# First norms of a decoder trunk: three of eight chunks of x go through GpSimd and ScalarE instead of VectorE

**Trace summary.** The page is one execution under the profiler, slowest core; times in us unless marked ns, Lnnn a source line. Parts: engine busy times, 40 slices in busy tenths (PEclk is TensorE's granted clock), DMA queues, the critical chain, the costliest instruction groups (busy, mean ns, idle before and its releaser), DMA issues.

```text
span 2130.6 us, 38291 instructions; the slowest of 8 cores (2120.8 to 2130.6 us)
## 1 busy us (share of the span) xinstructions
PE 2031.0 (95%) x12692; PEld 1028.2 (48%) x12692; DVE 1053.2 (49%) x1744; ACT 823.8 (39%) x1488; POOL 760.6 (36%) x683
## 2 busy tenths in 40 slices
PE   5889999999999999999979999999999999999997
PEld 2456665444444444444445666644444444444443
DVE  5745585334444444333586646743443533444437
ACT  4477855424223111111336786552242311111124
POOL 3514462423423333333244435434242333333330
PEclk9999999999999999999999999999999999999998
DMA  8110015634431222222232112264444122222214
GB/s 224 31 32 17 18 20 156 133 63 85 78 75 31 40 40 40 40 40 40 95 100 36 26 18 35 70 183 78 75 75 73 33 36 38 40 40 40 40 21 158
DMA packets 21788, 133.90 MB, mean 63 GB/s; under 512 B 2504, under 2 KB 4680, under 8 KB 14352
## 3 DMA queue, kind: packets, MB, share of 16 engines
q0 software_dynamic: 12816, 85.99, 22.6%
q1 hardware_dynamic: 8784, 45.47, 6.2%
HBM read 200.65 MB, written 16.78 MB: 102 GB/s over the span
## 4 chain that ended last, share of the span: by engine, by line
PE 83%; DVE 8%; issue 5%; ACT 2%; DMA 1%; POOL 1%; DVEq 0%; SPq 0%; ACTq 0%; POOLq 0%
PE ps L1121 20%; PE ps L1130 19%; PE ps L1092 15%; PE ps L1112 5%; PE ps L961 4%; PE ps L1103 4%; PE ps L1029 4%; PE ps L986 4%; PE ps L1070 2%; DVE hT L1217 1%; PE ps L936 1%; PE ps L972 1%; DVE tmpA L1233 1%; DVE xT_sb L1244 1%; DVE xT_sb L1327 1%
## 5 line engine op out<-in xcount | busy, mean ns | idle before, releaser
L1327 DVE TENSOR_TENSOR xT_sb<-ps,xT_sb 128x512 f32<-128x512 f32 (+1 forms) x584 | 397.9, 683 | 522.7 <-PE ps L1130 393.1
L1393 POOL TENSOR_TENSOR oT<-oT 128x512 bf16<-128x512 bf16 x256 | 270.9, 1059 | 630.1 <-ACT oT L1204 630.0
L1130 PE MATMUL ps<-oT,wr 128*128 128x512 bf16 (+1 forms) x2080 | 462.5, 377 | 13.1 <-DVE xT_sb L1327 13.1
L1121 PE MATMUL ps<-hT,wr 128*128 128x512 bf16 x2048 | 455.1, 379 | 1.3 <-DVE hT L1217 1.3
L1204 ACT ACTIVATE oT<-ps 128x512 bf16<-128x512 f32 x256 | 153.0, 598 | 660.3 <-PE ps L1121 654.4
L1185 ACT ACTIVATE xT_sb<-ps 128x512 bf16<-128x512 f32 (+1 forms) x624 | 326.8, 547 | 185.7 <-PE ps L1021 46.7
L1092 PE MATMUL ps<-hT,wr 128*128 128x512 bf16 x1536 | 363.1, 379 | 0.5 <-ACT xT_sb L1165 0.4
L1130 PEld LDWEIGHTS ps<-oT,wr 128*128 128x128 bf16 x2080 | 202.3, 98 | 258.7 <-issue 26.6
L1121 PEld LDWEIGHTS ps<-hT,wr 128*128 128x128 bf16 x2048 | 200.3, 98 | 242.0 <-issue 2.4
L961 PE MATMUL ps<-hT,wr 128*128 128x512 bf16 x768 | 220.8, 394 | 17.3 <-DVE hT L1217 9.6
L1092 PEld LDWEIGHTS ps<-hT,wr 128*128 128x128 bf16 x1536 | 149.7, 98 | 180.4 <-issue 2.9
(11 more groups left out here) (110 smaller groups left out, 1997.3 us busy)
## 6 DMA issues: line engine op xcount, KB each, us to landing
wr<-wstream POOLq DMA_DIRECT2D x42, 1024.0 KB, 8.6
wr<-wstream POOLq DMA_DIRECT2D x32, 960.0 KB, 8.1
wr<-wstream POOLq DMA_DIRECT2D x11, 768.0 KB, 7.1
xT_sb<-xT SPq DMA_DIRECT2D x16, 512.0 KB, 18.4
xT_sb<-xT SPq DMA_DIRECT2D x4, 2048.0 KB, 13.0
xspill<-xT_sb SPq DMA_DIRECT2D x4, 2048.0 KB, 7.2
xT_sb<-xspill SPq DMA_DIRECT2D x4, 2048.0 KB, 12.5
outT<-xT_sb SPq DMA_DIRECT2D x12, 512.0 KB, 2.6
```

Of the source, the lines that this page charges most:

```text
L1121: m = e.matmul(banks[s["bank"]][:, :], lhsT=wU[:, kc, s["j"] * 128:(s["j"] + 1) * 128], rhs=hT[:, kc, s["tt"] * 512:(s["tt"] + 1) * 512], ...
L1130: m = e.matmul(banks[s["bank"]][:, 0:s["n"]], lhsT=wD[:, jj, s["co"] * 128:(s["co"] + 1) * 128], rhs=uT[s["ui"]][:, jj, s["off"]:s["off"] ...
L1327: e.tensor_tensor(out=dst, in0=banks[s["bank"]][:, 0:n], in1=dst, op=ALU.add).then_inc(sem["x"], C.up("x", i))
L1393: e.tensor_tensor(out=uT[s["ui"]][:, s["j"], :], in0=r, in1=r, op=ALU.mult).then_inc(sem["u"], C.up("u", i))
```

**Timings so far.**

| what | value |
|---|---|
| median of the runs | 2130.1 us |
| the profiled execution | 2132.11 us, span 2130.6 us on core 1 |
| spans of the cores | 2120.8 to 2130.6 us |
| busy over the span | PE 95%, DVE 49%, ACT 39%, POOL 36% |
| PE busy, in tenths, of the first four fortieths of the span (53 us each) | 5, 8, 8, 9 |
| DVE busy in the same four | 5, 7, 4, 5 |
| PE busy from 0 to 17 / 17 to 33 / 33 to 40 / 40 to 50 / 50 to 75 us | 4.42 / 11.01 / 1.72 / 8.43 / 18.85 us |
| granted clock of PE in those five | 1.00 / 1.00 / 0.76 / 0.83 / 0.80 |
| DMA share in those five | 0.72 to 1.03 / 1.02 / 1.05 / 0.67 / 0.00 |

**Reference program.**

```python
def rms_norm(x, g):
    xf = x.astype(jnp.float32)
    y = xf * lax.rsqrt(jnp.mean(xf * xf, axis=-1, keepdims=True) + RMS_EPS)
    return (y * g.astype(jnp.float32)).astype(x.dtype)

def hybrid_layer(x, mem, pos, g_mix, w_in, ...):
    h = rms_norm(x, g_mix)
    z = h @ w_in          # q/k/v of 6 dilated-window heads, q/k/v of 6 MoBA heads, q of 4 memory heads, 3 gates
    ...                   # three attention branches, gated, summed, projected: y
    x = x + y @ w_o
    x = x + jnp.square(jax.nn.relu(rms_norm(x, g_mlp) @ w_up)) @ w_down
    return x
```

**Modification.** In layer 0's first norm, chunks 2, 4 and 6 of each tile are multiplied by the inverse root on POOL, in place in x, and then scaled by the gain and written to hT in bf16 by ACT. DVE makes chunks 0, 1, 3, 5 and 7 as before. In the plan the three multiplies of a tile stand together, ahead of its first `hmul`; the ACT steps stand in the order of the chunks. All other norms are as before. What waits for h now waits for DVE's and ACT's last chunk up to the one it needs.

```diff
@@ -118,6 +118,19 @@
     return ap.rearrange("p (r i) -> p r i", r=d)
 
 
+FIRST = (0, "x", 0)
+VIA_POOL = (2, 4, 6)
+
+
+def h_points(ver, tt, c):
+
+    if ver != FIRST:
+        return (("h", (ver, tt, c)),)
+    points = (("h", (ver, tt, max(k for k in range(c + 1) if k not in VIA_POOL))),)
+    via = [k for k in VIA_POOL if k <= c]
+    return points + ((("hp", (ver, tt, via[-1])),) if via else ())
+
+
 class Counts:
 
 
@@ -285,6 +298,15 @@
         r = add("rstd", bank=b, n=n, at=("stat", s["id"]), tb=tb, free=free)
         bank_left[b] = (("ln", r["id"]),)
         yield
+        if ver == FIRST:
+
+            for c in VIA_POOL:
+                add("xrstd", c=c, tt=tt, r=r["id"], tb=tb)
+            for c in range(8):
+                add("hscale" if c in VIA_POOL else "hmul", src=src, l=l, c=c, tt=tt, n=n, g=gidx, r=r["id"], tb=tb, ver=ver, over=over)
+                yield
+            left["tmpB"][tb] = h_points(ver, tt, 7)
+            return
         for c in range(8):
             if final:
                 s = add("out", c=c, tt=tt, r=r["id"], tb=tb, off=off, n=n)
@@ -591,7 +613,7 @@
             wu = w_next(l, T_UNIT)
             add("aug", l=l, which="set0", over=())
 
-        freed = {tt: (("h", (hv, tt, 7)),) + ((("xst%d" % tt, l),) if l else ()) for tt in range(NT)}
+        freed = {tt: h_points(hv, tt, 7) + ((("xst%d" % tt, l),) if l else ()) for tt in range(NT)}
         add("aug", l=l, which="mq", over=freed[0])
         add("aug", l=l, which="set1", over=freed[1])
 
@@ -837,9 +859,9 @@
 
 
 PE_SEMS = ("stat", "mk", "mv", "qk", "v", "score", "pv", "route", "bt", "qm", "gate", "mixp", "wo", "up", "down", "turn")
-ACT_SEMS = ("warm", "sqr", "ln", "rstd", "mk0", "mvt", "vt", "exp", "aln", "aexp", "qa", "qm0", "sig", "relu", "ocp")
+ACT_SEMS = ("hp", "warm", "sqr", "ln", "rstd", "mk0", "mvt", "vt", "exp", "aln", "aexp", "qa", "qm0", "sig", "relu", "ocp")
 DVE_SEMS = ( "h", "mk1", "shuf", "cosm", "qk1", "acc", "fin", "afin", "kmr", "kmb", "gsb", "top", "pick", "qm1", "prod", "x", "outmul", "frec")
-POOL_SEMS = ("eps", "ropefill", "own0", "own", "ones0", "kmb0", "vmones", "bt0", "vones", "sinm", "qk0", "y1", "y", "u")
+POOL_SEMS = ("xrstd", "eps", "ropefill", "own0", "own", "ones0", "kmb0", "vmones", "bt0", "vones", "sinm", "qk0", "y1", "y", "u")
 DMA_SEMS = ("w0v", "cb", "gcol", "memload", "rope", "kmz", "stored", "aug_set0", "aug_set1", "aug_mq", "augz1", "augz2")
 
 
@@ -956,7 +978,7 @@
                     if s["kc"] == 0:
                         w.wait_ge("w%d" % (s["wi"] % NSLOT), s["wi"])
                         w.all_of(s["bfree"])
-                    w.wait_ge("h", ((s["l"], "x", 0), s["tt"], s["kc"] + 1))
+                    w.all_of(h_points((s["l"], "x", 0), s["tt"], s["kc"] + 1))
                     for kc in (s["kc"], s["kc"] + 1):
                         m = e.matmul(banks[s["bank"]][:, :], lhsT=wv[:, kc, s["which"] * 128:(s["which"] + 1) * 128],
                                      rhs=hT[:, kc, s["tt"] * 512:(s["tt"] + 1) * 512], start=kc == 0, stop=kc == 7, skip_group_check=True)
@@ -980,7 +1002,7 @@
                         w.wait_ge("w%d" % (s["wi"] % NSLOT), s["wi"])
                         if s["wi"] == 0:
                             w.wait_ge("w0v", 0)
-                        w.wait_ge("h", ((s["l"], "x", 0), s["htt"], 7))
+                        w.all_of(h_points((s["l"], "x", 0), s["htt"], 7))
                         w.all_of(s["bfree"])
                     for kc in range(8):
                         m = e.matmul(banks[s["bank"]][:, ti * 128:(ti + 1) * 128], lhsT=hT[:, kc, s["tok"]], rhs=wv[:, kc, :],
@@ -1150,6 +1172,12 @@
                     e.activation(out=b, in_=banks[s["bank"]][:, 0:s["n"]], func=AF.Ln, bias=eps[:]).then_inc(sem["ln"], C.up("ln", i))
                     w.wait_ge("ln", i)
                     e.activation(out=b, in_=b, func=AF.Exp, scale=-0.5).then_inc(sem["rstd"], C.up("rstd", i))
+                elif k == "hscale":
+                    c, tt = s["c"], s["tt"]
+                    w.wait_ge("gcol", 0)
+                    w.wait_ge("xrstd", (tt, c))
+                    e.activation(out=hT[:, c, tt * 512:(tt + 1) * 512], in_=src_of(s), func=AF.Copy, scale=gcol[:, s["g"] * 8 + c:s["g"] * 8 + c + 1]).then_inc(
+                        sem["hp"], C.up("hp", (s["ver"], tt, c)))
                 elif k == "mk":
                     w.wait_ge("mk", i)
                     if s["l"] > 0:
@@ -1178,7 +1206,7 @@
                 elif k == "score":
                     n, l = s["t"]["n"], s["t"]["l"]
                     w.wait_ge("score", i)
-                    w.wait_ge("h", ((l, "x", 0), 2, 7))
+                    w.all_of(h_points((l, "x", 0), 2, 7))
                     if l > 0:
                         w.wait_ge("xst2", l)
                     w.all_of(s["free"])
@@ -1284,7 +1312,7 @@
                     u, hd, bk = t["u"], t["hd"], banks[t["o"]["bank"]]
                     w.wait_ge("pv", s["pv"])
                     if u == 3:
-                        w.wait_ge("h", ((t["l"], "x", 0), 3, 7))
+                        w.all_of(h_points((t["l"], "x", 0), 3, 7))
                         if t["l"] > 0:
                             w.wait_ge("xst3", t["l"])
                         e.tensor_copy(out=accA[:, hd, t["st0"]:t["st0"] + 512], in_=bk[:, :]).then_inc(sem["acc"], C.up("acc", i))
@@ -1358,6 +1386,10 @@
                         e.dma_start(out=wring[0][:, 2048:3072], in_=ws_d[s["t"], :, 2048:3072]).then_inc(sem["w0v"], C.up("w0v", 0, 16))
                         continue
                     e.dma_start(out=wring[s["slot"]][:, 0:s["n"]], in_=ws_d[s["t"], :, 0:s["n"]]).then_inc(sem[name], C.up(name, s["i"], 16))
+                elif k == "xrstd":
+                    c, tt = s["c"], s["tt"]
+                    w.wait_ge("rstd", s["r"])
+                    e.tensor_tensor(out=xT[:, tt, c, :], in0=xT[:, tt, c, :], in1=tmpB[s["tb"]][:], op=ALU.mult).then_inc(sem["xrstd"], C.up("xrstd", (tt, c)))
                 elif k == "vones":
                     w.all_of(s["over"])
                     e.memset(vt1[:, :, :, 64:128], 1.0).then_inc(sem["vones"], C.up("vones", s["l"]))
```

**Forecast.** The prediction took the load of x, then from 28.9 us VectorE, to bound the first 65 us, with TensorE nearly full afterwards. It summed 2130.1 + 15 (late start) - 4 (VectorE's relief) = 2141 us, range 2134 to 2148.

**Outcome.** Slower: a run takes 1.2% more time than it did.

The changed kernel took 2154.86 and 2157.39 us where the kernel before took 2127.42 to 2130.1 us: a ratio of 1.0118, 95% interval 1.0102 to 1.0135, which is 25 us of 2130. The forecast was 2141 us, 2134 to 2148.

The account below looks back on a forecast made before the run.

Parts of the forecast that it names:

- The step that was right: Layer 0's first norm: GpSimd's multiplies wait behind the second weight load; tile 0 finishes at about 37.4 us, 14.7 us later.
- the placement decides: First 65 us: GpSimd runs in order, so multiplies behind the second weight load wait for x until 32.65 us.
- The first miss, a size: Tile 1: eight squares take 4.8 us and the root 1.5, so its multiplies begin near 44, 15 us late.
- The main miss, a sign: VectorE-bound stretch to about 61 us: at most 6 us given back, less GpSimd's queue and ScalarE's waits; 4 us taken.
- case for a faster kernel: Norms of tiles 1 to 3: late start absorbed, only VectorE's relief left, 2127 us; no separate chance given.
- The relief that was counted: VectorE in the norms: twelve multiplies of 0.67 us removed, 8 us, nine of them (6 us) where VectorE bounds.
- The strongest way to the other side: Tiles 1 to 3: x has landed, three engines share the norms, late start absorbed; 2127 us, no separate chance given.

**Why the prediction was wrong, though it named the larger cause.**

A root below is the inverse root of one tile of 512 tokens, with which that tile's eight chunks are multiplied. The marker is the last step of the first unit's keys, the scaling of their averages. Where a mean is given, it is over the eight cores of the profiled executions.

**Main cause.** The change made the kernel 25 us slower (ratio 1.0118, 1.0102 to 1.0135). Most of it is a wait that had been there and harmless: GpSimd, which runs its program in order, stands at the second weight load until three quarters of x have landed, and the change put multiplies behind it that TensorE needs. In the profile after, the load is issued at 35.24 us after 25.24 us of waiting; tile 0's three multiplies, ready at 18.4 us, start at 35.78; ScalarE stands 18.77 us at its first scale and TensorE 16.64 us at hT. With the load issued later and all else as changed, the kernel took 2139.7 and 2141.0 us instead of 2154.9 and 2157.4, against 2131.4 before on the same chip: about 16 of the 25 us gone. The same move in the kernel before changed nothing (0.9995, 0.9983 to 1.0006). With only tile 0 by way of GpSimd and the load in its old place the kernel lost 18.5 us by the ratio and 15.5 by the medians. The other 9 us are lost in the tiles themselves: ScalarE's scales hold up the next tile's squares, which is the larger part, and GpSimd and VectorE slow each other's multiplies.

**The step that was right.** The prediction said that the placement decides, that tile 0's last chunk would come at 37.4 us instead of 22.66, and that ScalarE, in order, could not square tile 1 meanwhile. The chunk came at 40.30 us on the slowest core. 2.6 us of the 2.9 that this is over the forecast are no effect of the change: the part of x that GpSimd waits for released it at 35.24 us there and at 32.65 on the slowest core before, but the mean was 33.5 us after and 33.7 before, and the cores of either kernel range from 31.4 to 36.0. The Trainium skill, Perfetto Trace Analysis, section Tensor Engine Instruction (MATMUL, LD_WEIGHTS), says that "ACT/DVE/GPSIMD are strict FIFO"; the trace agrees, as for the last 17 of GpSimd's 25.24 idle us work that was ready stood behind the load.

**The first miss, a size.** Tile 1's multiplies were to begin at 44 us, 15 us late; its root was there at 48.05, 19.2 late on the slowest cores and 17.5 late in the mean, so the term was 2.5 us short. Most of that is a term summed too small: the squares and the root took 7.75 us from the last scale instead of the 6.3 summed from single rows. From the fifth square on each pair waits 0.40 to 0.65 us for a matmul of ones, and those alternate with the projection on TensorE. TensorE, which had stood for 16.64 us, was slow at first as well: two projection matmuls of 512 columns took 1.06 us at 41.45 us and 0.59 at 44.53, at a granted clock of 1.00 in the whole stretch from 38 to 48 us. The sum of the durations of one engine left out its handshake with another. (The prediction also read 4.31 us as TensorE's longest wait for hT; it was 4.45 us, for tile 0, but no term hangs on it.)

**The main miss, a sign.** The prediction gave back 4 us from tile 1 on: 6 us of VectorE's relief, less 2 for GpSimd's queue and for ScalarE's waits behind it. (Its case for a faster kernel, at 2127 us, counted only 3 us of the same relief.) Instead about 6 us more were lost there: from root 1 to root 2 passed 13.3 us where it was 7.0 before, 5.7 us more in the mean. The wrong step was to take VectorE as what still bounds that stretch, and to allow 2 us for the rest. ScalarE's scales stand in its order ahead of the next tile's squares. Before, ScalarE squared tile 2 while VectorE multiplied tile 1; after, its squares begin at 53.52 us, behind the third scale at 52.89, which waits for GpSimd's third multiply; TensorE shows it as waits of 5.51 and 5.35 us at the matmuls of ones. The chain became a loop: 5.5 us from the root to the last scale, of which ScalarE waits 3.4, and 7.8 us for eight squares and the next root. It cost time only from root 1 to root 2; from root 2 to root 3 passed 13.3 us after and 13.4 before, where ScalarE already waited 6.91 us in its squares of tile 3 for TensorE. With the load moved, tiles 1 to 3 alone by way of GpSimd lost 6.6 us with 14 us from root to root; all four tiles lost 9 us; leaving out the scales brought that to 3.6 us (ratio 1.0017, 1.0005 to 1.0029). That takes away the scales' own time of about 2 us a tile together with their place; the scales kept behind the next squares, which would isolate the order, were not run. With the in-place multiplies on VectorE and the scales kept the loss was 13 us, so ScalarE's waits delay the squares whichever engine it waits for, though there, too, GpSimd's rotary work slowed two of VectorE's multiplies.

**The relief that was counted never came.** The prediction took 0.67 us for each VectorE multiply saved, 8 us in all. The busy time of that line fell by 0.9 us (112.0 to 111.1) for twelve instructions fewer, as the rest grew slower beside GpSimd. The clearest pair: VectorE's five chunks of tile 0 took 3.40 us while GpSimd stood still and 6.51 us, with the load moved, beside its three multiplies; all eight on VectorE alone had taken 5.39 us. The trace of the kernel before already showed it: at 33.45 us two of VectorE's multiplies took 3.14 us beside GpSimd's rotary work, 1.57 each. What this costs the kernel was isolated for tile 0 only in the times of the roots. With the load moved, tile 1's root came 2.0 us late in the mean, with the scales and without them, and 0.0 late when VectorE made tile 0 alone. It fits the 3.6 us that stayed when the load was moved and the scales left out, where TensorE's first wait for VectorE's chunks was 5.33 us, 4.45 before.

**Why little was absorbed.** The strongest way to the other side was that the late start is hidden since all of x has then landed. With tile 0 alone late the roots of tiles 2 and 3 followed at 6.8 and 11.8 us where they had followed at 7.0 and 13.4 before; in the mean the roots of tiles 1, 2 and 3 were 17.6, 16.7 and 14.8 us late and the marker 16.5, so 1 to 3 us were won back. In the changed kernel the marker was 22.8 us late (22.5 in the mean), and the kernel 25; where the last 2 to 3 us arise was not traced.

**What to carry to other kernels.**

Before work is given to an idle engine, read what it idles on: an idle time that ends in a DMA wait is a gate for all that is put behind it, and moving the load may be cheaper than moving the work (here it gave back about 16 of 25 us, though the rest of the change still cost 9). Then look at what the receiving engine did next: here the second stage of a split operation stood ahead of the next tile's first stage, and turned two overlapping stages into a loop (13.3 us instead of 7.0 from one root to the next). And take the price of a moved instruction from a row in which both engines run (here 1.57 us a multiply), not from a row in which one stands (0.67).

**What the hardware did that was not expected.**

Multiplies of 128x512 fp32 on GpSimd and VectorE at the same time hold each other up so far that together they are slower than VectorE alone: tile 0's eight chunks took 5.39 us on VectorE, and with five of them on VectorE and three on GpSimd the five alone took 6.51. Alone VectorE takes 0.67 us for a chunk (eight in 5.39 us) and GpSimd 1.23 (three in 3.70). Beside each other GpSimd takes 1.53 (three in 4.60) and VectorE 1.73 (three in 5.19), and the scales that follow GpSimd's multiplies start 1.67 us apart: while both multiply, about two chunks in 1.67 us, 0.83 us each against 0.67. The Trainium skill, SBUF — State Buffer, section Who interferes with whom, says that a VectorE instruction with two SBUF inputs contends with a GpSimd instruction that reads SBUF; these rows agree, as both inputs of each multiply lie in SBUF.
